# Layer C of a hybrid encoder: the norm's root, the big exponential and the gate's product change places in the step

**Trace summary.** The page is one execution under the profiler, slowest core; times in us unless marked ns, Lnnn a source line. Parts: engine busy times, 40 slices in busy tenths (PEclk is TensorE's granted clock), DMA queues, the critical chain, the costliest instruction groups (busy, mean ns, idle before and its releaser), DMA issues. The chain is left out here.

```text
span 2908.8 us, 47676 instructions
## 1 busy us (share of the span) xinstructions
PE 2670.9 (92%) x17692; PEld 2163.5 (74%) x17692; DVE 1616.0 (56%) x3380; ACT 1471.3 (51%) x3263; POOL 45.2 (2%) x165
## 2 busy tenths in 40 slices
PE   6999999799999985999979998899988999599999
PEld 3788887477777764788858887688866888378887
DVE  3344334555656653677767777677776777621111
ACT  4455555445545543566656666566665666511000
POOL 0000000100000000000000000000000000000000
PEclk9899999799999997999989999999999999799999
DMA  4221221433333343533333334333334332322221
GB/s 179 101 93 74 81 91 63 145 103 115 135 107 120 130 156 99 147 102 100 95 120 92 102 102 124 109 103 101 97 94 133 95 102 70 121 86 96 106 87 59
DMA packets 272068, 308.04 MB, mean 106 GB/s; under 512 B 49944, under 2 KB 206107, under 8 KB 269755
## 3 DMA queue, kind: packets, MB, share of 16 engines
q1 hardware_dynamic: 269938, 300.73, 32.8%
q10 hardware_dynamic: 1992, 5.48, 0.5%
HBM read 221.85 MB, written 84.30 MB: 105 GB/s over the span
## 5 line engine op out<-in xcount | busy, mean ns | idle before, releaser
L2243 PE MATMUL bank<-h_high,region 128*128 128x256 f32 (+1 forms) x3072 | 590.7, 293 | 12.4 <-DMA h_low<-h1T_low_d 8.2
L2243 PEld LDWEIGHTS bank<-h_high,region 128*128 128x128 f32 x3072 | 489.1, 191 | 50.5 <-issue 29.9
L2243 PE MATMUL bank<-h_low,region 128*128 128x256 f32 (+1 forms) x1536 | 437.1, 285 | 0.0
L2243 PEld LDWEIGHTS bank<-h_low,region 128*128 128x128 f32 x1536 | 292.2, 190 | 0.0
L2075 DVE SCALAR_TENSOR_TENSOR conv_acc<-u,convw,conv_acc 128x256 f32<-128x256 f32 (+1 forms) x576 | 247.2, 484 | 27.1 <-ACT conv_acc L1959 24.8
L2234 PE MATMUL bank<-wz_high,h_high 128*128 128x512 f32 (+1 forms) x544 | 222.3, 409 | 20.0 <-DVE zs L2119 15.4
L2470 PE MATMUL bank<-region,yT_high 128*128 128x512 f32 (+1 forms) x544 | 212.4, 391 | 5.5 <-DVE yT_low L2435 5.5
L2234 PE MATMUL bank<-wz_high,h_low 128*128 128x512 f32 (+1 forms) x544 | 214.8, 395 | 0.0
L2234 PE MATMUL bank<-region,h_high 128*128 128x512 f32 (+1 forms) x544 | 214.6, 395 | 0.0
L1497 PE MATMUL bank<-region,h0T_high 128*128 128x512 f32 (+1 forms) x544 | 177.5, 408 | 3.8 <-DMA h0T_low<-h0T_low_d 3.8
L2443 DVE TENSOR_TENSOR x_in<-x_in,bank 128x512 f32<-128x512 f32 (+1 forms) x34 | 23.3, 686 | 274.0 <-PE bank L2470 274.0
(11 more groups left out here) (317 smaller groups left out, 6082.3 us busy)
## 6 DMA issues: line engine op xcount, KB each, us to landing
h_high<-h1T_high_d SPq DMA_DIRECT2D x64, 512.0 KB, 6.0
h_low<-h1T_low_d SPq DMA_DIRECT2D x64, 512.0 KB, 6.7
acb<-acT SPq DMA_DIRECT2D x64, 512.0 KB, 3.9
yT<-yT_t SPq DMA_DIRECT2D x64, 256.0 KB, 3.5
yT_in<-yT SPq DMA_DIRECT2D x16, 1024.0 KB, 5.6
xin<-in_x_prompt SPq DMA_DIRECT2D x16, 512.0 KB, 3.7
h0T_high_d<-hT_high SPq DMA_DIRECT2D x16, 512.0 KB, 2.6
h0T_low_d<-hT_low SPq DMA_DIRECT2D x16, 512.0 KB, 3.5
```

The costliest lines, as they stand in the source:

```text
L2243: ins = M(out, wt[:, k, col:col + P], y[h.par][:, k, h.h0:h.h0 + h.n], start=(k == 0 and p == 0), stop=(k == KT - 1 and p == 2))
```

**Timings so far.**

| | before |
|---|---|
| median of 3 runs | 2906.23 us (2902.0 to 2909.79) |
| the profiled execution | 2910.68 us, span 2908.8 us |
| granted TensorE clock | 0.965 |
| PE busy | 2670.9 us, 92% |
| DVE busy | 1616.0 us, 56% |
| ACT busy | 1471.3 us, 51% |

**Computes.**

```python
def ssd_scan(x, Bm, Cm, dt, A, S0):            # chunked
    ...
        acum = jnp.cumsum(dtc * A, axis=1)
        seg = acum[:, :, None] - acum[:, None, :]
        lm = jnp.exp(jnp.where(causal, seg, -jnp.inf))
        cb = jnp.einsum('btgn,bsgn->btsg', cc, bc)
        y = jnp.einsum('btsg,btsgh,bsgh,bsghp->btghp', cb, lm, dtc, xc)
        y = y + jnp.einsum('btgn,bghpn->btghp', cc, S) * jnp.exp(acum)[..., None]
        ...
def c_mixer(x, rms_g, w_in, conv_w, conv_b, dt_bias, a_log, d_skip, g_y, w_out, S0, conv_state):
    ...
    h = rms_norm(x, rms_g)
    z, xbc, dt = _split(h @ w_in, SPLIT_C)
    xbc, new_conv = causal_conv(xbc, conv_state, conv_w, conv_b)
    xbc = jax.nn.silu(xbc.astype(F32))
    ...
    y, S = ssd_scan(xs, Bm, Cm, dt, A, S0)
    y = y + d_skip.astype(F32).reshape(G_C, HPG_C)[..., None] * xs
    y = y.reshape(B, L, G_C, D_INNER_C // G_C) * jax.nn.silu(z.astype(F32)).reshape(B, L, G_C, D_INNER_C // G_C)
    y = rms_norm(y, g_y.reshape(G_C, D_INNER_C // G_C)).reshape(B, L, D_INNER_C)
    return x + y.astype(x.dtype) @ w_out, S.reshape(B, H_C, P_C, N_C), new_conv
```

**Modification.** On ScalarE the norm's logarithm and its exponential become a function of their own, which runs ahead of the eight clamped differences of the decays; the big exponential over the differences leaves `decays` and stands behind the tanh of the channels. On VectorE the gate's product stands right behind the mask, ahead of three other operations. The load of the next decays waits for the differences, no longer for their exponential. All operations and their sizes stay.

```diff
             def load_ac(x, before):
-                done(sp, s["e_made"], before)
+                done(sp, s["ed_made"], before)
                 done(sp, s["xdt_made"], before)
...
                 for h in range(HPG):
                     ins = A(ed[0:R, h, 0:R], acb[0:R, h, 0:R], ACT.Relu, scale=-1.0, bias=dtk[0:R, HPG + h:HPG + h + 1])
                 ins.then_inc(s["ed_made"], 1)
-                done(act, s["ed_made"], x)
-                A(ed[0:R, :, 0:R], ed[0:R, :, 0:R], ACT.Exp, scale=-1.0).then_inc(s["e_made"], 1)
...
-            def norm(x):
+            def norm_root(x):
                 R = x.R
                 link.tile(x.u)
                 done(act, s["y_var"], x)
                 link(A(st[0:R, 2:3], st[0:R, 1:2], ACT.Ln))
                 A(st[0:R, 3:4], st[0:R, 2:3], ACT.Exp, scale=-0.5).then_inc(s["y_ln"], 1)
+
+            def norm(x):
+                R = x.R
                 done(act, s["y_rstd"], x)
                 A(yn[0:R, :], yb[0:R, :], ACT.Copy, scale=st[0:R, 5:6]).then_inc(s["yn_made"], 1)
                 act.preload_act_table_set("exp_and_others")
...
                 A(eal[:, :], acb[:, :, R - 1], ACT.Exp).then_inc(s["eac_made"], 1)
+                if prv is not None:
+                    norm_root(prv)
                 decays(cur, prv)
                 if prv is not None:
                     norm(prv)
                 if cur.half is not None:
                     tanh(cur.half)
+                done(act, s["ed_made"], cur)
+                A(ed[0:R, :, 0:R], ed[0:R, :, 0:R], ACT.Exp, scale=-1.0).then_inc(s["e_made"], 1)
                 if nxt is not None:
                     gate(nxt, prv)
...
                 norm_sum(last)
+                norm_root(last)
                 norm(last)
...
                 V.tensor_tensor(ed[0:R, :, 0:R], ed[0:R, :, 0:R], cbm[0:R, 0:R].unsqueeze(1).to_broadcast([R, HPG, R]),
                                 ALU.mult).then_inc(s["m_made"], 1)
+                if nxt is not None:
+                    gate(nxt)
                 V.tensor_tensor(heads(xd[0:R, :]), heads(B_XT[0:R, :]), ...
...
                 cw(V.tensor_tensor(yb[0:R, :], yb[0:R, :], xd[0:R, :], ALU.add))
-                if nxt is not None:
-                    gate(nxt)
                 done(dve, s["sup_full"], x)
```

**After the run.** New time over old: 0.9774, so faster.

The changed kernel takes 2840.9 us (median; 2836.9 to 2843.5), against 2906.68 us before (2902.0 to 2909.79) on the same chip: ratio 0.9774, 95% interval 0.9756 to 0.9792, 65.8 us less. The profiled execution has a span of 2841.6 us at a granted clock of 0.967 (before 2908.8 us at 0.965).

A forecast was written before the change was run, and what follows sets the result against it. The prediction took TensorE to bound layer C; gate waits 15.4, channel waits 11, seams 18 and restarts 8 us made 52 us, less a little for new waits, giving 2856 us, between 2836 and 2882 us.

The forecast's parts named there:

- the mechanism on ScalarE: Plain step: with the root first, VectorE loses nearly all of its 2.70 us wait; channels are ready some 2 us earlier.
- TensorE sets the pace, and idles only in short waits.: Layer C: the matrix engine sets the pace, idling 32.2 us for channels, 21.2 us for normed rows, 15.4 us for gate's product.
- 15.4 us of gate waits go: Layer C: TensorE's waits for the gate's product vanish as VectorE makes it three operations earlier, gaining 15.4 us.
- Restarts, 8 us.: TensorE's slower first multiplies after waits go: 56 times 0.11 us and some at the turnings, 8 us.
- About 22 ordinary waits for the channels, 11 us.: Layer C: of TensorE's 31 waits for the channels, about 22 ordinary ones of some 0.5 us go, 11 us.
- Nine steps at the seams, 18 us.: Nine steps between groups, where only about 2 us of a longer chain go, 18 us in sum.
- The fear that the late exponential is waited for: Its 1.06 us lands on the matrix path in most of 68 steps, costing 72 us, about 2926 us; slower, chance 0.04.

**Why the prediction was right, and where its sum was not.**

The prediction gave 2856 us, and 2840.9 us were measured: 66 us gained where 50 were forecast. The direction, the mechanism on ScalarE and the range held.

**What the time was.** The main cause of the gain is ScalarE's new order, with the norm's root ahead of the eight differences and the big exponential behind the tanh: with it alone the kernel took 2870.4 us against 2905.1 us, 35 us less. With the gate's product moved up alone it took 2904.6 us, no change; with both 2840.9 us, 30 us less again. A plain step (a tile in the middle of a group of heads) has two limits, and the kernel before took the longer of the two each time:

| limit of a plain step | even tiles, us | odd tiles, us | read from |
|---|---|---|---|
| ring of VectorE and ScalarE work | 18.70 | 19.50 | gate's product alone moved up |
| TensorE, with its wait for the gate | 18.82 | 18.88 | ScalarE's order alone |
| TensorE, without it | 18.31 | 18.32 | the whole change |
| the kernel before, measured | 18.82 | 19.50 | |

In the ring VectorE and ScalarE wait for each other. It runs from one update of the state to the next, with VectorE's wait of 2.70 us for the norm's root in it; in odd tiles it also passes through TensorE, which turns the channels that were just activated. With the new order the channels are activated 10.27 us behind the state update and not 12.48 us, so that the ring falls below TensorE's work, and only there is the gate's earlier product worth something. In the changed kernel VectorE waits 1.80 us for TensorE in a plain step. In a stretch of about six plain steps, PE is now busy without a gap (stretch, length, then busy us of PE; before, then after):

```profile
1645.00:1756.20 111.20, 108.77 (x929) 93.05 (x928) 81.28 (x165) 70.08 (x152) 0.97 (x5) 1.00 0.33 87
```

```profile
1645.00:1756.20 111.20, 111.20 (x961) 97.84 (x960) 84.65 (x171) 74.45 (x158) 1.81 (x12) 1.00 0.38 103
```

The granted clock is 1.00 in both, the 2.4 GHz level, so the clock has no part in this difference.

**"TensorE sets the pace, and idles only in short waits."** This step failed where it mattered. It held in the even plain steps by 0.12 us (18.82 against 18.70 us); in the odd ones the ring was 0.62 us longer than TensorE's own step (19.50 against 18.88 us). An engine that is 98% busy in a stretch (108.77 of 111.20 us) can still follow another's pace, or lead it by next to nothing. The prediction read TensorE's list of waits and not VectorE's, which waits 2.70 us for ScalarE in a plain step, and for TensorE 0.16 us or less in an even one and 0.82 us, for the turning itself, in an odd one.

**"15.4 us of gate waits go", as a term by itself.** It fails alone: the gate's product moved up without ScalarE's new order gains nothing, because the wait comes back before the channels are turned (TensorE's wait for the activated channels in layer C grew from 32.2 to 60.9 us, some 7 us of it from a shifted last step). The term is real only together with the other. That a sum of independent terms came out on the right side is luck: both parts were in the change.

**"Restarts, 8 us."** This term was mis-sized. The gate's waits with their restarts were put at 15.4 us and 56 times 0.11 us, some 22 us; behind the short ring, the earlier gate product measured 29.5 us, and 0.5 us in a plain step (18.82 and 18.88 us to 18.31 and 18.32 us). A wait of 0.27 us (15.4 us in 56) is counted only from the listed end of the state's product, 1.12 us behind its start, yet without the wait the gate's first multiply starts 0.56 us behind it. What is lost beyond the wait stands in the busy time: from ScalarE's order alone to the whole change it fell by 11.5 us in layer C for nearly the same multiplies, beside the 15.7 us of gate waits.

**"About 22 ordinary waits for the channels, 11 us."** The prediction took 22 of TensorE's 31 waits for the activated channels at 0.5 us each. This too was small: odd plain steps were 0.68 us longer than even ones, 24 of them, 16 us, and that difference is gone once ScalarE's order is changed (18.88 against 18.82 us).

**"Nine steps at the seams, 18 us."** This held: the nine steps at the three changes of the group of heads take 205.1 us instead of 223.2 us, 18 us less, and all steps at the seams, the first and the last ones with them, 325.2 us instead of 345.7 us. Here TensorE still waits for the ring, and every part of the ring counts. With the exponential put back in front of the normed rows the seams lose 9.2 us again, with the root put back behind the differences 21.6 us; the plain steps lose 1.3 and 2.3 us in these two runs, so there either move is nearly enough to bring the ring below TensorE's work. With both moves taken back, and the gate's product still moved up, 63.7 us are lost (2904.6 against 2840.9 us), about twice the sum of the 10.4 and 22.2 us that the single ones cost.

**The fear that the late exponential is waited for** did not come true. In the changed kernel VectorE waited for it once in the whole of layer C:

```profile
DVE xw L2139 <- ACT ed L2029: 3.7, 1, 3.7
```

The exponential could move behind the tanh without a further table load: ScalarE's page in the Trainium skill ("ScalarE: Activation LUTs", Table sets: the hidden batching unit) has exp followed by tanh in one set, at one load. The trace agrees for the other order of the two: the tanh starts at 1690.47 us behind one load of 1.28 us, and the exponential follows at 1691.22 us with no load between; ScalarE has 3263 instructions in both kernels.

Not shown by a run: what each ScalarE move is worth without the gate's move, why the seams lost more than expected with the root put back, and why they took 4.2 us more with the gate's product alone moved up.

**What to carry to other kernels.**

Before waits of the busiest engine are added up as gains, measure one whole step of it, and look at the other engines' waits over the same step. A ring of two other engines that takes as long as the busiest engine's step, or nearly so, caps the gain: removing one of the busiest engine's waits alone then moves the wait and not the time (here 0.12 us in half of the plain steps, and nothing in the total). Shorten the ring first; the remaining waits of the busiest engine are worth removing only then, and here two moves of 0 and 35 us made 66 together. Price such a wait by the starts of the multiplies around it, not by the idle time in the profile.

**What the runs showed of the hardware beyond what was expected.**

The idle time before a matmul understates what the wait costs. A gate wait shown as 0.23 us delayed the following multiplies by 0.50 us, from 1.19 to 1.69 us behind the start of the state's product. Without the wait the gate's first multiply starts 0.56 us behind that start, although the product's two records are listed as lasting 1.12 us.
